# Expert slots given out by rank of token count, in 20 passes instead of 23

## The diff under test

The eight experts 4 to 11 keep fixed places, in two groups of four with three passes each. The other 24 are ranked on the chip by their number of tokens, and their places follow the rank: rank 0 has no slots and goes through overflow trips, ranks 1 to 11 have 96 slots, ranks 12 to 22 have 64, rank 23 has 32. Nine further groups hold them: two of three passes, one of two, and six of one pass, of which five give two strips to each of two experts. In all there are 20 passes in 11 groups. VectorE works out the ranks in pass 0 and the list of overflow trips in pass 1 (before, in pass 0); SyncE and ScalarE read expert numbers and list rows of ranked experts from memory. There is always at least one overflow trip.

```diff
-MAXOV = 24
+MAXOV = 28
 GROUP = 4
 CG = P // GROUP
 SUB = 32
 NB32 = PT * H
-NPASS = NE // GROUP * (GROUP - 1) - 1
-LOOPED = NE - 2
-CAPS = [CAP] * LOOPED + [0, 2 * (P // GROUP)]
+FIXED = range(4, 12)
+RANKED = NE - len(FIXED)
+OWN3, OWN2 = GROUP - 1, GROUP // 2
+GROUPS = [((0, 1, 2), OWN3, 3), ((4, 5, 6), OWN3, 7),
+          ((1, 2, 3), OWN3, 4), ((12,), OWN2, 13), ((14,), OWN2, 15), ((5, 6, 7), OWN3, 8), ((16,), OWN2, 17),
+          ((18,), OWN2, 19), ((20,), OWN2, 21), ((9,), OWN3, 23), ((10, 11), OWN3, 22)]
+NFIXED = 2
+PASSES = [(g, j) for g, (own_of, _, _) in enumerate(GROUPS) for j in range(len(own_of))]
+NPASS = len(PASSES)
+FIRST = [PASSES.index((g, 0)) for g in range(len(GROUPS))]
+LISTS_AT = {1: (2,), 2: (3, 4), 3: (5,), 4: (6, 7), 5: (8, 9), 6: (10,)}
...
+        def load_own_gu(q, expert=None):
+            expert = own(q) if expert is None else expert
+            sp.dma_start(gu_slot(q), gu_rows(expert)).then_inc(gu_in(q), 16)
...
+                    def expert_of(g, r):
+
+                        if g < NFIXED:
+                            return FIXED[r]
+                        return e.value_load(by_rank[0:1, r:r + 1, 0], min_val=0, max_val=NE - 1)
+                    e.wait_ge(rank_ready, 1)
                     for q in range(NA, NPASS):
+                        g, j = PASSES[q]
+                        mine = expert_of(g, GROUPS[g][0][j])
                         if q >= EARLY + NA:
                             e.wait_ge(gu_done, q - NA + 1)
-                            load_own_gu(q)
+                            load_own_gu(q, mine)
                         e.wait_ge(dn_done, q - NA + 1)
-                        load_own_dn(q)
-                        g = (q + 1) // (GROUP - 1)
-                        if q % (GROUP - 1) == GROUP - 2 and g < NE // GROUP:
-                            load_shared_gu(g)
-                            load_shared_dn(g)
+                        load_own_dn(q, mine)
+                        if j == 0 and g >= NFIXED:
+                            theirs = expert_of(g, GROUPS[g][2])
+                            e.wait_ge(gu_done, FIRST[g - 1])
+                            load_shared_gu(g, theirs)
+                            e.wait_ge(dn_done, FIRST[g - 1])
+                            load_shared_dn(g, theirs)
...
+                    def four(strips, out, lhsT, mine, theirs, start, stop):
 
                         for j in range(GROUP):
                             at = slice(j * CG, (j + 1) * CG)
-                            last = pe.matmul(out[at, :], lhsT[:, at], theirs if j == GROUP - 1 else mine,
+                            last = pe.matmul(out[at, :], lhsT[:, at], mine if j < strips else theirs,
...
+                    def row_of(r):
+                        return e.value_load(by_rank[0:1, r:r + 1, 1], min_val=0, max_val=NE * SLOTS)
+
+                    def ranked_list(g):
+                        mine, strips, theirs = GROUPS[g]
+                        seg, n = strips * CG, len(mine)
+                        for j, r in enumerate(mine):
+                            act.dma_start(lst[0:seg, FIRST[g] + j, :], tab_d[ds(row_of(r), seg), :]
+                                          ).then_inc(lst_in[g], 16)
+                        rest = tab_d[ds(row_of(theirs), n * (P - seg)), :].rearrange("(j s) c -> s j c", s=P - seg)
+                        act.dma_start(lst[seg:, FIRST[g]:FIRST[g] + n, :], rest).then_inc(lst_in[g], 16)
...
+                        if q in LISTS_AT:
+                            e.wait_ge(rank_ready, 1)
+                            for g in LISTS_AT[q]:
+                                ranked_list(g)
...
+                def ranks(e):
+
+                    def link(ins):
+
+                        chained[0] += 1
+                        ins.then_inc(ochain, 1)
+                        e.wait_ge(ochain, chained[0])
+                    link(dve.tensor_tensor(key[:, :], base[:, :], C("slot0"), ALU.subtract))
+                    link(dve.scalar_tensor_tensor(out=key[:, :], in0=key[:, :], scalar=float(NE), in1=C("keybias"),
+                                                  op0=ALU.mult, op1=ALU.add))
+                    link(dve.tensor_tensor(above[:, :, :], mid(key[:, :], NE), bc(key[:, :], NE), ALU.is_gt))
+                    link(dve.tensor_reduce(rank[:, :], above[:, :, :], AX.X, ALU.add))
+                    here = cmpm[:, 0:RANKED, :]
+                    link(dve.tensor_tensor(here, mid(rank[:, :], RANKED), bc(C("rank")[:, 0:RANKED], NE), ALU.is_equal))
+                    link(dve.tensor_tensor(here, here, mid(C("expert"), RANKED), ALU.mult))
+                    link(dve.tensor_reduce(ove[:, 0:RANKED], here, AX.X, ALU.add))
+                    dve.tensor_copy(by_rank[0:1, :, 0], ove[0:1, 0:RANKED])
+                    link(dve.tensor_scalar(ovs[:, 0:RANKED], ove[:, 0:RANKED], float(SLOTS), None, ALU.mult))
+                    dve.tensor_copy(by_rank[0:1, :, 1], ovs[0:1, 0:RANKED]).then_inc(rank_ready, 1)
...
+                    link(dve.tensor_scalar(caps[:, :], rank[:, :], 1.0, float(CAP), ALU.is_ge, ALU.mult))
+                    for first, more in ((12, -CG), (23, -CG), (24, 2 * CG)):
+                        link(dve.tensor_scalar(told[:, :], rank[:, :], float(first), float(more), ALU.is_ge, ALU.mult))
+                        link(dve.tensor_tensor(caps[:, :], caps[:, :], told[:, :], ALU.add))
+                    link(dve.memset(step[:, :], 0.0))
+                    link(dve.tensor_tensor(step[:, 0:NE - 1], caps[:, 1:], caps[:, 0:NE - 1], ALU.subtract))
                     cnt = cumb[:, :]
-                    link(dve.tensor_tensor(cnt, base[:, :], C("slotcap"), ALU.subtract))
+                    link(dve.tensor_tensor(cnt, base[:, :], C("slot0"), ALU.subtract))
+                    link(dve.tensor_tensor(cnt, cnt, caps[:, :], ALU.subtract))
...
+                            ranks(e)
+                        if q == 1:
                             overflow_order(e)
```

More of the change, by code:

```diff
@@ L108, in constants @@
     tok = np.arange(NT)[None, :] * P + row
-    parts["slotcap"] = np.broadcast_to((SLOTS * np.arange(NE) + np.array(CAPS))[None, :], (P, NE))
-    parts["capstep"] = np.broadcast_to(np.append(np.diff(CAPS), 0)[None, :], (P, NE))
+    expert = np.arange(NE)
+    parts["expert"] = np.broadcast_to(expert[None, :], (P, NE))
+    parts["keybias"] = np.broadcast_to((-expert - 1e6 * np.isin(expert, list(FIXED)))[None, :], (P, NE))
     parts["token"] = tok
@@ L1088, in build @@
         novl = sb("novl", [1, 1], I32, ctx=weights)
+        by_rank = sb("by_rank", [1, RANKED, 2], I32, ctx=weights)
         def gu_of(ap):
@@ L1103, in build @@
         picked = [space[:, GU + k * 2 * D:GU + (k + 1) * 2 * D] for k in range(NB)]
-        ln2g, ln2b = (space[:, k * D:(k + 1) * D] for k in range(2))
-        listed, order_ready = kept("listed"), kept("order_ready")
+        ln2g, ln2b = (space[:, 3 * GU + k * D:3 * GU + (k + 1) * D] for k in range(2))
+        listed, order_ready, rank_ready = kept("listed"), kept("order_ready"), kept("rank_ready")
         gathered = [kept(f"gathered{k}") for k in range(2)]
@@ L1114, in load_list @@
             seg, at = P - CG, slice((GROUP - 1) * g, (GROUP - 1) * (g + 1))
-            mine = tab_d[GROUP * g * SLOTS:shared(g) * SLOTS, :].rearrange("(j s) c -> s j c", s=SLOTS)
+            mine = tab_d[own((GROUP - 1) * g) * SLOTS:shared(g) * SLOTS, :].rearrange("(j s) c -> s j c", s=SLOTS)
             theirs = tab_d[shared(g) * SLOTS:shared(g) * SLOTS + CAP, :].rearrange("(j s) c -> s j c", s=CG)
@@ L1133, in own @@
         def own(q):
-            return GROUP * (q // (GROUP - 1)) + q % (GROUP - 1)
+            g, j = PASSES[q]
+            return FIXED[GROUPS[g][0][j]]
         def shared(g):
-            return GROUP * g + GROUP - 1
+            return FIXED[GROUPS[g][2]]
         def gu_slot(q):
@@ L1146, in gu_count, with load_own_dn, load_shared_gu, load_shared_dn @@
             return 16 if q < EARLY else 16 * ((q - EARLY) // NA) + 16
[L1148 to L1158, removed]
+        def load_own_gu(q, expert=None):
+            expert = own(q) if expert is None else expert
+            sp.dma_start(gu_slot(q), gu_rows(expert)).then_inc(gu_in(q), 16)
+        def load_own_dn(q, expert=None):
+            expert = own(q) if expert is None else expert
+            sp.dma_start(wdn_a[q % NA], dn_rows(expert)).then_inc(dn_a_in[q % NA], 16)
+        def load_shared_gu(g, expert=None):
+            expert = shared(g) if expert is None else expert
+            sp.dma_start(wgu_s[g % ND], gu_rows(expert)).then_inc(gu_s_in[g % ND], 16)
+        def load_shared_dn(g, expert=None):
+            expert = shared(g) if expert is None else expert
+            sp.dma_start(wdn_s[g % ND], dn_rows(expert)).then_inc(dn_s_in[g % ND], 16)
         with ExitStack() as c2:
@@ L1962, in build @@
             cmpm = sb("cmpm", [P, MAXOV, NE], ctx=c4)
+            above = sb("above", [P, NE, NE], ctx=c4)
```

(54 more changed lines are left out.)

## The program it belongs to

```python
def hier_moe(h, w_rg, b_rg, w_re, b_re, w_gate, w_up, w_down):
    ...
    onehot_g = jax.nn.one_hot(jnp.argmax(lg, axis=-1), N_EXPERT_GROUPS, dtype=jnp.float32)
    ...
    top_v, top_i = lax.top_k(le_sel, TOP_K_FINE)
    wk = jax.nn.softmax(top_v, axis=-1) * pg_sel[..., None]
    ...
    for gi in range(N_EXPERT_GROUPS):
        a = jnp.einsum('bld,edf->blef', h, w_gate[gi])
        b = jnp.einsum('bld,edf->blef', h, w_up[gi])
        act = jax.nn.silu(a) * b * gate[:, :, gi, :, None]
        y = y + jnp.einsum('blef,efd->bld', act, w_down[gi])
    return y
```

## Where the time went without the edit

| what | before |
|---|---|
| time, median of 3 runs | 1039.32 us (1037.68 to 1045.81) |
| the profiled execution's own time | 1037.69 us |
| its span in the trace | 1035.9 us |
| TensorE busy | 921.5 us (89%) |
| VectorE busy | 460.0 us (44%) |
| moved by DMA | 186.90 MB, mean 180 GB/s |
| mean granted clock of TensorE | 0.951 |

### Its profile

The page is one execution under the profiler, slowest core; times in us unless marked ns, Lnnn a source line. Parts: engine busy times, 40 slices in busy tenths (PEclk is TensorE's granted clock), DMA queues, the critical chain, the costliest instruction groups (busy, mean ns, idle before and its releaser), DMA issues. The chain is left out here.

```text
span 1035.9 us, 13486 instructions
## 1 busy us (share of the span) xinstructions
PE 921.5 (89%) x5336; PEld 544.5 (53%) x5336; DVE 460.0 (44%) x1011; ACT 182.9 (18%) x391; POOL 254.6 (25%) x242
## 2 busy tenths in 40 slices
PE   6999999999989989999999995289799999989582
PEld 4578788655557637676666653233333333333131
DVE  2275545768422346676677755341111111111086
ACT  0142143211123202111121010011111111111112
POOL 0243223141031402124323112212111121110157
PEclk9999999999998789999999998589999999999986
DMA  7101121140664231131114033668779999999684
GB/s 314 41 1 42 41 69 41 44 82 27 191 164 136 114 92 61 48 116 52 59 55 173 20 117 141 253 242 340 292 289 385 416 424 420 398 382 405 268 306 155
DMA packets 63006, 186.90 MB, mean 180 GB/s; under 512 B 22821, under 2 KB 37225, under 8 KB 53641
## 3 DMA queue, kind: packets, MB, share of 16 engines
q1 hardware_dynamic: 35376, 155.73, 39.0%
q0 software_dynamic: 7952, 19.09, 4.9%
q10 hardware_dynamic: 19616, 11.24, 4.0%
HBM read 164.59 MB, written 29.50 MB: 187 GB/s over the span
## 5 line engine op out<-in xcount | busy, mean ns | idle before, releaser
L2122 PE MATMUL e<-space,xgT 128*32 128x512 f32 x1040 | 163.4, 595 | 4.9 <-issue 2.8
L507 PE MATMUL pj<-space 128*128 128x384 f32 (+1 forms) x384 | 121.1, 477 | 12.2 <-DMA space<-in_xt_dram 8.4
L507 PEld LDWEIGHTS pj<-space 128*128 128x128 f32 x384 | 73.6, 193 | 57.3 <-issue 15.3
L2122 PE MATMUL e<-space,acT 128*32 128x512 f32 x552 | 83.2, 592 | 0.7 <-ACT acT L2200 0.7
L2122 PE MATMUL e<-szT,acT 128*32 128x512 f32 x184 | 82.7, 592 | 0.0
L2284 DVE SCALAR_TENSOR_TENSOR ac<-sg,lst,e 128x256 f32<-128x256 f32 x23 | 11.0, 479 | 155.5 <-ACT sg L2196 155.5
L2122 PEld LDWEIGHTS e<-space,xgT 128*32 128x32 f32 x1040 | 44.6, 110 | 65.1 <-issue 64.0
L2057 POOL DMA_INDIRECT picked_dram<-yo,lst x23 | 22.7, 988 | 205.7 <-PE e L2106 160.1
L1407 PE MATMUL b<-space 128*128 128x512 f32 x144 | 67.0, 608 | 0.5 <-DVE xt L1772 0.5
L1407 PE MATMUL b<-space,yaT 128*128 128x512 f32 x144 | 66.3, 605 | 0.0
L2122 PE MATMUL e<-qkvT,xgT 128*32 128x512 f32 x432 | 64.5, 600 | 0.0
(11 more groups left out here) (373 smaller groups left out, 1480.6 us busy)
## 6 DMA issues: line engine op xcount, KB each, us to landing
space<-in_w_gate_up_dram SPq DMA_DIRECT2D x22, 2048.0 KB, 17.8
space<-in_w_down_dram SPq DMA_DIRECT2D x23, 1024.0 KB, 12.4
qkvT<-in_w_gate_up_dram SPq DMA_DIRECT2D x10, 2048.0 KB, 11.6
szT<-in_w_down_dram SPq DMA_DIRECT2D x8, 1024.0 KB, 17.0
space<-picked_dram SPq DMA_DIRECT2D x8, 1024.0 KB, 5.9
space<-in_wcol_dram SPq DMA_DIRECT2D x14, 512.0 KB, 3.5
qkvT<-h_dram SPq DMA_DIRECT2D x9, 512.0 KB, 12.8
space<-in_w_out_dram SPq DMA_DIRECT2D x1, 4096.0 KB, 15.5
```

Source lines behind the costliest of these rows:

```text
L507: last = pe.matmul(pj[par][:, bank * 512:bank * 512 + m], wblk[par][:, k, :], xT[:, k, a:a + m], start=(k == order[0]), stop=(k == order[-1]))
L2122: last = pe.matmul(out[at, :], lhsT[:, at], theirs if j == GROUP - 1 else mine, start=start, stop=stop)
```

## Forecast, written ahead of the run

The prediction took TensorE and the DMA to be both full in the expert stage, with the bytes unchanged. Gains of 8 and 7 us less 7 us lost left 8 us: 1031 us, range 1014 to 1054.

## Timing with the edit

Change in run time: +1.5%.

| what | before | after |
|---|---|---|
| time, median (4 runs each) | 1038.77 us (1037.68 to 1045.81) | 1056.76 us (1051.57 to 1059.78) |
| ratio to before, 95% interval | | 1.0153 (1.0093 to 1.0214) |
| the profiled execution's own time, its span | 1037.69 us, 1035.9 us | 1059.78 us, 1057.9 us |
| TensorE busy | 921.5 us (89%) | 909.4 us (86%) |
| moved by DMA | 186.90 MB, mean 180 GB/s | 186.87 MB, mean 177 GB/s |

What follows compares the result with a forecast made beforehand.

Steps and rivals of the forecast that it cites:

- TensorE's passes are not the pace, because the bytes stay: Expert stage: three passes fewer would be worth 35 us only if TensorE alone set the pace; 32 loads stay 32.
- 8 us from running the DMA at its best rate: Expert stage, 780 to 960 us: at 424 GB/s the 73.06 MB take 172 us instead of 180; 8 us gained.
- 7 us at the end, where `h` is loaded beside the last products and the DMA isn't full: End of the expert stage: the 4.6 MB of h fall behind the weights, beside the last products; 7 us gained.
- 7 us lost to the ranks and late requests: Expert stage: trip list known a pass later, so trip weights late; shared weights of two-expert passes late; 7 us lost.
- The passes of two whose shared weights are asked for late: Expert stage, passes of two experts: shared weights requested late; counted within the 7 us loss, without a size of its own.
- The other side: further trips at 1052 us: Overflow trips: each expert of ranks 12 to 22 above 64 tokens adds about 20 us; 1052 us with one.

## Looking back

### Why the prediction was wrong

The main cause of the measured outcome: behind the overflow trip the expert stage is held by the bytes of its weights, which the change leaves as they are, so three passes fewer gained nothing (235.1 us there, before 233.4); and ahead of it the ranking delays the trip, which cost 13 us. So the step that failed is the sum of the gains: 8 us from a faster DMA and 7 us at the stage's end were counted, and neither came, while the loss at the trip was 13.4 us and not 7. The forecast of 8 us won became 18 us lost.

- *TensorE's passes are not the pace, because the bytes stay.* Right. It was argued that 32 loads of 3 MB remain and that the DMA was already full. From pass 4 to the end of the passes the stage took 233.4 us with 19 passes and 235.1 us with 16; from 780 us to about the last weights the DMA moved 406 and 407 GB/s. In the changed kernel the DMA's share was 0.94 to 1.02 in every window of 20 us from 780 to 980 us, also where TensorE stood waiting. With 24 MB of weights left out of either kernel, the same three passes did pay: that part of the stage took 204.3 us with 20 passes and 229.4 us with 23, and the whole kernel came to 1019.82 and 1031.08 us. The kernel of 23 passes won only 7 us from the missing bytes, because there TensorE's 11.68 us a pass and the DMA were both close to the limit. With the ranks written into the program, and nothing worked out on the chip, the 20 passes took 1045.84 us against 1037.72 us before.
- *8 us from running the DMA at its best rate.* This term failed. The prediction took 424 GB/s, the best of the windows read, as a rate that could be kept. The mean stayed at 407 GB/s, because 406 was already the mean of a full DMA: before, from 780 to 960 us, the two large queues took 84.5% and 14.1% of its engines' time, and after the change 83.7% and 14.4%. The Trainium skill, in "DMA: Bandwidth & Descriptors", section Bandwidth, gives 425 GB/s as measured for a transfer of 16 MB with one core of a pair at work. The fullest windows of 20 us here are close to that (424 before, 428 after); the mean over the stage is not.
- *7 us at the end, where `h` is loaded beside the last products and the DMA isn't full.* This term failed. From the first of these loads to the first load of results it took 31.9 us before (947.17 to 979.09) and 33.5 us after (968.11 to 1001.63). The last weights landed 13.4 us behind their request before and 13.2 us after (at 959.59 and 980.33), and from there to the load of results it was 19.5 and 21.3 us: the end came no closer to the last weights.
- *7 us lost to the ranks and late requests.* The mechanism was right and its size was off: the first part of the stage, from the first gather of rows to the trip's end, lost 13.4 us. VectorE had the list of trips 40.8 us after the first gather (678.72 to 719.49) instead of 27.8 us (671.35 to 699.13). SyncE issues its loads in the order of the program and waited 33.4 us for the list (before 21.2), so not only the trip's weights but all loads behind them were held back: the DMA moved 23 GB/s from 700 to 720 us, where it had moved 333. Then they were asked for together, and the trip's rows, asked for 8.1 us behind them instead of 15.9, took 16.6 us instead of 10.1 (6.5 us lost). TensorE, having waited 8.9 us, had a granted clock of 0.50, the lower of its two levels (1.2 GHz), from 742.72 to 754.72 us, over the turning of these rows and the first of the trip's products; its 16 gate and up matmuls took 765 ns each instead of 706 (1.7 us lost with the turning of the rows). Moving the list by one pass in the old kernel, and nothing else, cost 12 us by the median (1050.08 us) and 9.2 us in the first part by its trace.
- *What the prediction did not have in these 7 us.* The other 5.2 of the 13.4 us: VectorE also has to copy out TensorE's results, did so only when its list was done, and TensorE waited 2.5 us for it and worked slower behind, so the trip's rows were asked for 52.0 us behind the first gather instead of 46.8. No run changes this alone; with the list moved alone they were asked for at 46.8 us. Nor is the ranking all of it: with the ranks written into the program and the list made as early as before, the first part was still 6.3 us longer than before, and why stays open.
- *The passes of two whose shared weights are asked for late.* They were counted in these 7 us. With 24 MB left out, 8.0 us of waits for weights remained, against 29.5 us with all bytes. As the DMA was busy all the time with all bytes, lateness is the small part there.
- *The other side: further trips at 1052 us.* The time came out near this by luck, for another reason. There was one trip; all ranked experts fit into their slots.

So the sum should have been: nothing gained by the passes, and 13 us lost at the trip. The profiled runs differ by 22.0 us: 7.4 had come before the stage, 13.4 in its first part, 1.7 in its second, and 0.5 were won behind it. The remaining few us of the 18 by the medians lie within the spread of runs, 1036 to 1047 us for the kernel before alone.

### What to carry to other kernels

Where two engines are both full, taking work from one of them gains little until the other has less to do as well (here nothing for three passes, 7 us for 24 MB, and 25 us for the three passes once the bytes were gone): count bytes and passes, and ask which of the two sums the change makes smaller. A mean rate in a stretch where the DMA is already full is the rate to reckon with; the best window is not to be had on average. And a value that the loading engine waits for holds back every load behind it in the program: here what it cost was the delay of all these loads and the slower fetch of rows behind them, and the engine that computed it was late with its other work too.

### What the runs showed of the hardware

- A gather of 128 rows of 4 KB took 4.2 to 4.4 us as the first of the stage. The trip's gather, of the same size, took 10.1 us in the kernel before, with the DMA full, and 16.6 and 17.6 us in the two kernels where it was asked for only 8.1 and 6.6 us behind a burst of held-back loads; in one kernel with 15.5 us between them it took 14.3 us, so the burst is not the whole reason.
- With both filled, the DMA kept 406 to 407 GB/s over 180 to 200 us in two kernels whose loads come in another order.
- Not every short wait of TensorE showed in its granted clock. In the changed kernel's windows of 20 us, a wait of 8.9 us went with 0.66 (1.00 is its upper level, 2.4 GHz, and 0.50 the lower, 1.2 GHz), one of 5.5 us with 0.83, two of 2.9 and 3.9 us with 0.91, and another of 3.9 us (824.98 to 828.84) with 1.00. Behind the wait of 8.9 us the eight turnings of the trip's rows took 1.98 us, in the kernel before, behind one of 2.4 us, 1.11 us.
